# Statistics of a convolution branch nine turns earlier, Q projected from the last tile on, and w_out loaded in three pieces

## The chip, the cores and the metric

One core of one Trainium2 chip runs the whole kernel. The metric is the device time of one execution in microseconds. Below, PE is TensorE (PEld its weight loads), DVE is VectorE, ACT is ScalarE, POOL is GpSimd, and SP is the engine whose queue issues most DMAs.

## The reference, cut to what matters

One layer of an encoder block on 1024 tokens of width 1024: two branches read one RMSNorm of x, a gated depthwise convolution with 31 taps over 512 channels and an attention of 8 heads over at most 256 selected keys; their outputs, joined, go through w_out and are added to x, and a mixture of 32 experts follows.

```python
u = glu_val * jax.nn.sigmoid(glu_gate)
u = causal_depthwise_conv(u, conv_w[l], conv_b[l])
u = jax.nn.silu(layernorm(u, conv_norm_g[l], conv_norm_b[l]))
q = rope(q.reshape(B, S, N_HEADS, HEAD_DIM), positions)
k = rope(k.reshape(B, S, N_HEADS, HEAD_DIM), positions)
a = dsa_attention(q, k, v, qi, ki, wi, positions)
h = h + jnp.concatenate([u, a], axis=-1) @ w_out[l]
h = h + moe_ffn(rmsnorm(h, norm_ffn_g[l]), w_router[l], b_router[l], w_gate_up[l],
                b_gate_up[l], w_down[l], b_down[l])
```

Positions are 0 to 1023, so a tile of 128 queries sees only the keys up to its own tile. The kernel looks at the positions at run time and takes the body that is built for this ("causal" is true in all that follows). All arithmetic is fp32.

## The kernel before

Every engine has its own program, written out by hand, and semaphores tie them together; no scheduler moves anything. The stages in order: RMSNorm of x; index keys and queries; index scores and the selection of 256 keys for each token (DVE and ACT); the gated products of the convolution; the projections of V, K and Q, 8 tiles of 128 tokens each (`project`, L1566); attention; the output projection with the router (`moe_tensor`, L838 to L847); the experts (L917, L925).

**Projections.** A loop of 26 steps on PE projects V, K, Q tile by tile. Each K or Q tile is rotated by DVE (L293 to L303, semaphore `s_rotB`), turned by PE (L1574) and copied by ACT into kT or qT (`copy_tp`, L1356, and L1480; `s_tpv`). Between rotations DVE does steps of the convolution of channels 256 to 511 (`conv_steps`, L1940). `CONV_PER_ROTATION` is 4 and 3 in turn, 4 come first, and the last two follow in the attention loop (`CONV_BESIDE`).

**Channels 128 to 255** of the convolution are formed by ACT and POOL: ACT multiplies the shifted input by one tap (`second_products`, L1406 and L1411) into one of four buffers `second_prod`, and POOL issues a DMA that adds it into `conv_acc[1]` (L1757, `s_dconv`). There are 30 such products and additions. 21 products are made beside the rotations of K and Q, the other nine in the attention loop (`second_rest`). Each side waits for the other:

```python
                    if k >= 5:
                        act.wait_ge(s_dconv, 16 * (k - 4))
...
                if k >= 2:
                    pool.wait_ge(s_dconv, 16 * (k - 1))
```

**Attention.** A loop over 32 turns i, tile 7 first, four pairs of heads for each tile (`tile_of`). In turn i PE forms the logits of turn i (L1652), turns the probabilities of i - 2 (L1666) and multiplies those of i - 3 by v (L1679). DVE takes masked maxima of turn i (`maxima`, L1986, L1990) and normalises turn i - 1 (`normalise`, L1996, L1999). ACT copies the turned probabilities of i - 2 (L1493) and takes the exponentials of i (L1503). Probabilities lie in four buffers (`P_RING`). The logits of a turn wait for the maxima of the turn before, since they share a bank, or of the one before that where a tile has at most 512 keys.

**The norm of the convolution** runs inside this loop, placed by `STAT` (18): in turn STAT + 1 PE sums over channels by a product with ones (`conv_stat`, L1687, 8 matmuls), and again at STAT + 3, + 5 and + 7. The first of them waits for all of the convolution:

```python
                    if i == STAT + 1:
                        pe.wait_ge(s_pconv, TAPS - 1)
                        pe.wait_ge(s_dconv, 16 * (TAPS - 1))
                        pe.wait_ge(s_conv, (CC - 2) * TAPS)
```

DVE centres at STAT + 2 and + 4 (L2005), ACT squares at + 3 and + 6 (L1512), takes the square root at + 9 (L1534), and from + 10 on DVE inverts 1024 columns (L2011) and scales eight half channels, two in each of four turns (`scale_channels`, L2013, L2014). Behind the loop ACT takes eight sigmoids (L1541) and DVE multiplies (L2058, `s_uo`).

**w_out** (4 MB) lies where the masks of the selection and `second_prod` were, row k of it over the mask of tile k and one half of a product buffer. SP loads it whole (L1326) behind the last maximum and the last addition. Then SP waits for all eight products of `s_uo`, loads small parameters, and then x again (`x_again`, L599). The output projection does for each token tile the attention half (L838, `CC` to `KD`), then the turns of h of the tile before (L816), then the convolution half (L847). DVE adds x (L1051), and the turns of h wait for that.

Of the kernel before, what the change touches and what calls it, by code (L numbers as in the profile page):

```python
# [17 lines left out]
P = 128  # L18
SEQ = 1024
D = 1024  # L20
KD = D // P
NT = SEQ // P
# [5 lines left out]
HEADS = 8  # L28
# [27 lines left out]
CONV_BESIDE = {False: 4, True: 1}  # L56
SECOND_PRODUCTS = (1, 1, 2)
STEPS = NT * PAIRS
STAT = 18
# [31 lines left out]
def build(nc, x, positions, norm_mix_g, w_in, idx_k_norm_g, idx_k_norm_b, conv_w, conv_b,  # L91
# [3 lines left out]
    with ctx:  # L95
# [174 lines left out]
        s_wout = sem("w_out_loaded")  # L270
# [529 lines left out]
        def moe_tensor(pe):  # L800
# [30 lines left out]
            for t in range(NT + 1):  # L831
# [10 lines left out]
                if t < NT:  # L842
                    if t % 4 == 0:
                        pe.wait_ge(s_uo, CC * (1 + t // 4))
                    for n in range(2):
                        for k in range(CC):
                            last = nc.tensor.matmul(wo_banks(t)[:, n, :], mix(k, t), wout[:, k, 512 * n:512 * n + 512],  # L847
                                                    start=False, stop=(k == CC - 1))
# [426 lines left out]
        def _(sp):  # L1275
# [54 lines left out]
        def _(act):  # L1330
# [132 lines left out]
            for i in range(3 * NT + 2):  # L1463
# [6 lines left out]
                if i >= 2 and rotated(i - 2) is not None:  # L1470
                    t, r = (i - 2) % NT, rotated(i - 2)
# [12 lines left out]
            def attention(causal):  # L1484
# [30 lines left out]
                for i in range(STEPS + 5):  # L1515
# [9 lines left out]
                    if i % 2 == 0:  # L1525
                        next(second_rest, None)
# [18 lines left out]
        def _(pe):  # L1545
# [64 lines left out]
            either(pe, causal_flag, index_products)  # L1610

            pe.wait_ge(s_w["gate"], 16)
            pe.wait_ge(s_w["val"], 16)
            pe.wait_ge(s_raw, U_V)
            pe.wait_ge(s_relu, NT * HEADS)
            for i in range(2 * CC):
                m, n = i // 2, i % 2
                if i >= 2:
                    pe.wait_ge(s_gluc, 2 * (i - 1))
                for w, bank in ((wbuf[1], 4 + i % 2), (wbuf[0], i % 2)):  # L1620
                    for k in range(KD):
                        last = nc.tensor.matmul(ps[:, bank, :], w[:, k, m * P:m * P + P],  # L1622
                                                hnT[:, k, 512 * n:512 * n + 512], start=(k == 0), stop=(k == KD - 1))
                last.then_inc(s_glu, 1)
            pe.wait_ge(s_gluc, 4 * CC)
            for i in range(3 * NT + 2):
                if i % NT == 0 and i < 3 * NT:
                    pe.wait_ge(s_w["vkq"[i // NT]], 16)
                if i < 3 * NT:
                    project(U_V + i, i % NT, w_vkq[i // NT], 512)  # L1630
                if i >= 2 and rotated(i - 2) is not None:
                    r = rotated(i - 2)
                    pe.wait_ge(s_rotB, r + 1)
                    turn4(J_K + r, lambda a: rot[r % 2][:, a * P:a * P + P])
            pe.wait_ge(s_ident, 1)

            def attention(causal):
# [4 lines left out]

                def logits(i):

                    t, pair = tile_of(i), i % PAIRS
                    parts = key_parts(t, causal)
                    for n, k0, w in parts:
                        for e in range(2):
                            if n == 0 and logits_before(i, causal) >= 0:
                                pe.wait_ge(s_mx, 2 * logits_before(i, causal) + e + 1)  # L1650
                            r = HD * e
# [452 lines left out]
```

## Time and profile before

| what | us |
|---|---|
| median of 3 runs | 2405.58 |
| lowest and highest run | 2404.03, 2406.16 |
| time of the profiled execution | 2405.2 |
| its span, first to last instruction | 2403.4 |
| PE busy | 2267.3 |
| DVE busy | 1180.7 |
| ACT busy | 579.4 |
| mean granted clock of PE | 0.969 |

The profile is of one execution. Busy times are sums over the span. A time at the start of a row is counted from the first instruction. "[x <-Y]" behind a row is how long the engine stood idle before it and what released it. The granted clock is a share of full speed, so 1.00 is 2.4 GHz and 0.5 is 1.2 GHz, and values between are mixtures of both levels.

### The profile page before, as it was taken

Reading aid. Unit: us, or ns where it says so; the run is one execution under the profiler, and the core shown is the slowest. Engines: PE = TensorE matmul, PEld = TensorE weight load, DVE = VectorE, ACT = ScalarE, POOL = GpSimd, SP = SyncE. Lnnn points to the kernel's source line nnn. Section 1 sums busy time; section 2 is a strip of 40 time slices with the busy share of each in tenths; the row PEclk is TensorE's granted clock in tenths of the full one; section 3 lists DMA queues with packets and bytes.
Section 4 is the critical chain, followed back from the end, with each engine's and each line's share of the span. In section 5 each row is a group of like instructions: output and inputs, shape, how many; then the busy total and the mean of one; then the engine's idle time right before and its main releaser. Section 6 shows DMA issues by size and latency. Waiting matters only on the chain.

```text
span 2403.4 us, 39001 instructions
## 1 busy us (share of the span) xinstructions
PE 2267.3 (94%) x15618; PEld 1917.9 (80%) x15618; DVE 1180.7 (49%) x2973; ACT 579.4 (24%) x1221; POOL 564.3 (23%) x532
## 2 busy tenths in 40 slices
PE   7899999889698899999999999999999999999992
PEld 5434444465354898999999999999999999999992
DVE  6499999865534445334333433433334333343333
ACT  4268812386311111111111111111111111111112
POOL 0003512210000233323322322323223222232310
PEclk9899999899799899999999999999999999999996
DMA  6110105531421998898998988879879788796833
GB/s 184 36 36 1 71 0 88 94 59 25 143 98 73 360 363 297 307 326 304 314 311 290 319 302 308 313 270 321 288 271 326 265 305 302 254 329 241 296 129 150
DMA packets 237983, 526.84 MB, mean 219 GB/s; under 512 B 35200, under 2 KB 39680, under 8 KB 237760
## 3 DMA queue, kind: packets, MB, share of 16 engines
q1 hardware_dynamic: 207888, 449.07, 53.9%
q0 software_dynamic: 29904, 75.14, 10.8%
q8 instruction: 130, 2.13, 0.4%
q14 instruction: 61, 0.50, 0.1%
HBM read 474.48 MB, written 33.95 MB: 212 GB/s over the span
## 4 chain that ended last, share of the span: by engine, by line
PE 86%; DVE 9%; ACT 3%; issue 2%; DMA 1%; DVEq 0%; SPq 0%; ACTq 0%
PE ps L917 42%; PE ps L925 21%; PE ps L1566 7%; PE ps L1622 5%; PE ps L838 2%; PE ps L847 2%; DVE arena L1865 2%; PE ps L1652 1%; PE ps L1666 1%; PE ps L881 1%; PE ps L1679 1%; PE ps L1687 1%; ACT arena L1493 1%; DMA arena<-in_w_out 1%; DVE arena L1261 1%
## 5 line engine op out<-in xcount | busy, mean ns | idle before, releaser
L917 PE MATMUL ps<-arena 128*128 128x128 f32 (+8 forms) x8192 | 1032.6, 288 | 3.9 <-issue 3.9
L917 PEld LDWEIGHTS ps<-arena 128*128 128x128 f32 x8192 | 1015.7, 191 | 9.2 <-issue 4.0
L925 PE MATMUL ps<-arena 128*128 128x128 f32 (+8 forms) x4096 | 508.9, 286 | 0.0
L925 PEld LDWEIGHTS ps<-arena 128*128 128x128 f32 x4096 | 505.9, 191 | 0.0
L1160 DVE TENSOR_SCALAR arena<-ps,arena 128x128 f32<-128x128 f32 (+8 forms) x256 | 93.8, 367 | 560.7 <-PE ps L917 560.5
L684 POOL DMA_INDIRECT h_scratch<-arena x151 | 162.9, 1079 | 828.4 <-DVE arena L1151 797.7
L752 ACT ACTIVATE arena<-arena 128x128 f32<-128x128 f32 (+8 forms) x256 | 82.6, 323 | 957.3 <-DVE arena L1160 957.3
L1566 PE MATMUL ps<-arena 128*128 128x512 f32 (+1 forms) x640 | 239.5, 532 | 3.7 <-DVE arena L297 2.5
L1144 DVE STREAM_TRANSPOSE arena<-arena 128x320 f32<-128x320 f32 (+2 forms) x128 | 62.7, 491 | 338.2 <-ACT arena L761 337.6
L666 POOL DMA_INDIRECT arena<-xn_scratch,arena x151 | 144.7, 958 | 326.1 <-DVE arena L1002 228.4
L1566 PEld LDWEIGHTS ps<-arena 128*128 128x128 f32 x640 | 110.5, 192 | 118.2 <-issue 112.9
L676 POOL DMA_INDIRECT arena<-h_scratch,arena x151 | 146.4, 970 | 197.9 <-DMA h_scratch<-arena 161.3
L761 ACT ACTIVATE arena<-ps,arena 128x128 f32<-128x128 f32 (+8 forms) x256 | 94.0, 380 | 398.7 <-PE ps L925 398.7
L1622 PE MATMUL ps<-arena 128*128 128x512 f32 x256 | 111.8, 599 | 3.7 <-ACT arena L1423 3.7
L1622 PEld LDWEIGHTS ps<-arena 128*128 128x128 f32 x256 | 49.2, 193 | 66.2 <-issue 66.2
L1880 DVE TENSOR_SCALAR_CACHE_REDUCE arena<-arena 128x384 bf16<-128x384 f32 (+4 forms) x130 | 98.8, 816 | 1.2
L1166 DVE TENSOR_TENSOR arena<-arena 128x128 f32<-128x128 f32 (+8 forms) x256 | 79.2, 309 | 31.3 <-ACT arena L752 2.4
L1162 DVE TENSOR_SCALAR arena<-ps,arena 128x128 f32<-128x128 f32 (+8 forms) x256 | 91.6, 358 | 0.0
L1106 DVE STREAM_TRANSPOSE arena<-arena 128x256 f32<-128x256 f32 x151 | 82.7, 609 | 13.3 <-DMA arena<-xn_scratch,arena 13.3
L1168 DVE SCALAR_TENSOR_TENSOR arena<-arena 128x128 f32<-128x128 f32 (+8 forms) x256 | 79.2, 309 | 8.9
L1757 POOL DMA_DIRECT2D arena<-arena x30 | 36.5, 1218 | 191.8 <-ACT arena L1411 101.1
L1740 POOL TENSOR_TENSOR arena<-arena 128x1024 f32<-128x1024 f32 x30 | 60.7, 2024 | 63.9 <-ACT arena L1397 40.9
(283 smaller groups left out, 1758.0 us busy)
## 6 DMA issues: line engine op xcount, KB each, us to landing
arena<-in_w_gate_up SPq DMA_DIRECT2D x126, 2048.0 KB, 14.6
arena<-in_w_down SPq DMA_DIRECT2D x32, 4096.0 KB, 16.0
arena<-arena POOLq DMA_DIRECT2D x30, 512.0 KB, 5.0
arena<-in_w_in SPq DMA_DIRECT2D x6, 2048.0 KB, 8.1
arena<-in_x SPq DMA_DIRECT2D x16, 512.0 KB, 6.3
xn_scratch<-arena SPq DMA_DIRECT2D x9, 512.0 KB, 2.6
h_scratch<-arena SPq DMA_DIRECT2D x9, 512.0 KB, 3.6
arena<-in_w_out SPq DMA_DIRECT2D x1, 4096.0 KB, 12.9
```

The lines of the kernel that those rows point to most:

```text
L666: nc.gpsimd.indirect_dma_start(xg[:, i, :], None, x_quarters, bass.IndirectOffsetOnAxis(slot_idx[it.slot][:, i:i + 1], 0)).then_inc(s_gat, 16)
L676: nc.gpsimd.indirect_dma_start(h_rows[:, i, :], None, h_quarters, bass.IndirectOffsetOnAxis(slot_idx[it.slot][:, i:i + 1], 0)).then_inc(s_ ...
L684: nc.gpsimd.indirect_dma_start(h_quarters, bass.IndirectOffsetOnAxis(slot_idx[it.slot][:, i:i + 1], 0), h_rows[:, i, :], None).then_inc(s_ ...
L761: nc.scalar.activation(yT[:, f % 4, 0:it.width], ps[:, 3 + f % 4, 0:it.width], ACT.Identity, bias=biasdT[:, f, place]).then_inc(s_yT, 1)
L917: last = nc.tensor.matmul(ps[:, j % 3, a * CAP:a * CAP + w], w_gu[j // 4][:, k, a, c:c + P], xgT[:, k, 0:w], start=(k == 0), stop=(k == KD ...
L925: return nc.tensor.matmul(ps[:, 3 + f % 4, 0:w], w_dn[it.down][:, k, P * f:P * f + P], hT[:, k, 0:w], start=(k == 0), stop=(k == FJ - 1))
L1106: V.transpose(xgT[:, :, 32 * i:32 * i + 32], xg[:, i, :].rearrange("p (b j) -> p j b", j=KD)).then_inc(s_xgT, 1)
L1160: V.tensor_scalar(gmin[:, 0:w], ps[:, j % 3, 0:w], biasT[:, j, place], LIMIT, ALU.add, ALU.min).then_inc(s_glm, 1)
L1162: V.tensor_scalar(umin[:, 0:w], ps[:, j % 3, CAP:CAP + w], biasT[:, FJ + j, place], LIMIT + 1.0, ALU.add, ALU.min).then_inc(s_glm, 1)
L1566: last = nc.tensor.matmul(ps[:, u % 2, 0:n], hnT[:, k, t * P:t * P + P], w[:, k, 0:n], start=(k == 0), stop=(k == KD - 1))
L1622: last = nc.tensor.matmul(ps[:, bank, :], w[:, k, m * P:m * P + P], hnT[:, k, 512 * n:512 * n + 512], start=(k == 0), stop=(k == KD - 1))
L1880: V.tensor_scalar((ranks.bitcast(BF16), selg)[t % 2][:, 0:w], score[:, t, 0:w], bits[:, t:t + 1], None, ALU.is_lt, ALU.add, accum_out=coun ...
```

## The change

1. Q is projected, rotated, turned and copied from tile 7 down to tile 0 (`tile_projected`), on all engines. K and V keep their order.
2. The logits of turn 0 go to banks 4 to 7 and are issued in the last but one step of the projection loop, behind a wait for the copy of the first Q tile. For this PE's index products, projections and attention are one body under one branch.
3. `STAT` is 9 instead of 18, so the statistics stand in turns 10, 12, 14 and 16, the centring in 11 and 13, the square root in 18, and the inverse and the scaling in turns 19 to 22. ACT makes one of the nine remaining products in every turn (0 to 8) instead of every second.
4. Behind the last rotation DVE does no convolution steps; the five that remain are done one each in turns 1 to 5.
5. w_out is loaded in three pieces: the attention half behind maximum 32 and the last addition, rows 1 to 3 of the convolution half behind maximum 56, row 0 behind the last. PE waits for the latter two only before its first convolution half, whose rows it takes in falling order.

```diff
-CONV_BESIDE = {False: 4, True: 1}
+CONV_BESIDE = {False: 7, True: 1}
-STAT = 18
+STAT = 9
...
+        def tile_projected(i):
+
+            return i % NT if i < 2 * NT else NT - 1 - i % NT
...
         def logit_bank(i, e, causal):
 
-            return 2 * e + (i % 2 if keys_of(tile_of(i), causal) <= 512 else 0)
+            return 2 * e + (4 if i == 0 else i % 2 if keys_of(tile_of(i), causal) <= 512 else 0)
 
         def logits_before(i, causal):
 
-            return i - 2 if i and keys_of(tile_of(i - 1), causal) <= 512 else i - 1
+            return -1 if i < 2 else i - 2 if keys_of(tile_of(i - 1), causal) <= 512 else i - 1
...
                     if t % 4 == 0:
                         pe.wait_ge(s_uo, CC * (1 + t // 4))
+                    if t == 0:
+                        pe.wait_ge(s_woutc, 32)
                     for n in range(2):
-                        for k in range(CC):
+                        for k in reversed(range(CC)):
...
-            sp.wait_ge(s_mx, NT * HEADS)
+            wout_src = w_out[0].rearrange("(k p) n -> p k n", p=P)
+            sp.wait_ge(s_mx, 2 * PAIRS * (NT - CC))
             sp.wait_ge(s_dconv, 16 * (TAPS - 1))
-            sp.dma_start(wout, w_out[0].rearrange("(k p) n -> p k n", p=P)).then_inc(s_wout, 16)
+            sp.dma_start(wout[:, CC:KD, :], wout_src[:, CC:KD, :]).then_inc(s_wout, 16)
+            sp.wait_ge(s_mx, 2 * PAIRS * (NT - 1))
+            sp.dma_start(wout[:, 1:CC, :], wout_src[:, 1:CC, :]).then_inc(s_woutc, 16)
+            sp.wait_ge(s_mx, 2 * PAIRS * NT)
+            sp.dma_start(wout[:, 0:1, :], wout_src[:, 0:1, :]).then_inc(s_woutc, 16)
             moe_sync(sp)
...
-                    t, r = (i - 2) % NT, rotated(i - 2)
+                    t, r = tile_projected(i - 2), rotated(i - 2)
...
-                    if i % 2 == 0:
-                        next(second_rest, None)
+                    next(second_rest, None)
...
+            def projections(causal):
...
-                    project(U_V + i, i % NT, w_vkq[i // NT], 512)
+                        project(U_V + i, tile_projected(i), w_vkq[i // NT], 512)
...
+                    if i == 3 * NT:
+                        pe.wait_ge(s_tpv, J_K + NT + 1)
+                        logits(0, causal)
...
-                    if i < STEPS:
-                        logits(i)
+                    if 1 <= i < STEPS:
+                        logits(i, causal)
...
-            either(pe, causal_flag, attention)
+            def index_to_attention(causal):
+                index_products(causal)
+                projections(causal)
+                attention(causal)
+
+            either(pe, causal_flag, index_to_attention)
...
-                    rotate(V, link, ps[:, r % 2, :], rot[r % 2], r % NT, (s_qkr, r + 1)).then_inc(s_rotB, 1)
-                    for _ in range(CONV_PER_ROTATION[causal][r % 2]):
-                        next(conv, None)
+                    rotate(V, link, ps[:, r % 2, :], rot[r % 2], tile_projected(NT + r), (s_qkr, r + 1)).then_inc(s_rotB, 1)
+                    if r < 2 * NT - 1:
+                        for _ in range(CONV_PER_ROTATION[causal][r % 2]):
+                            next(conv, None)
...
-                    if i < STAT:
+                    if 1 <= i < STAT:
```

On PE, at the end of the projections and the start of attention (L1566 projects, L1574 turns Q, L1652 logits, L1666 turns probabilities), before:

```order
L1566 MATMUL ps<-arena 128x512 x8
L1574 MATMUL ps<-arena 128x128 x4
L1566 MATMUL ps<-arena 128x512 x8
L1574 MATMUL ps<-arena 128x128 x12
L323 COMPARE_AND_BRANCH
L1652 MATMUL ps<-arena 128x512 x12
L1666 MATMUL ps<-arena 128x128 x16
```

and now (L1577, L1585, L1630, L1680 are the same four):

```order
L1585 MATMUL ps<-arena 128x128 x4
L1577 MATMUL ps<-arena 128x512 x8
L1585 MATMUL ps<-arena 128x128 x8
L1630 MATMUL ps<-arena 128x512 x4
L1585 MATMUL ps<-arena 128x128 x4
L1630 MATMUL ps<-arena 128x512 x8
L1680 MATMUL ps<-arena 128x128 x16
```

Four matmuls of logits (eight records in the trace, which has two for each fp32 matmul) stand ahead of the last turn of Q now, and no branch is left in between.

On PE, around the first statistic (L1687 before), in turns 18 to 20:

```order
L1652 MATMUL ps<-arena 128x512 x2
L1666 MATMUL ps<-arena 128x128 x8
L1679 MATMUL ps<-arena 64x128 x10
L1652 MATMUL ps<-arena 128x512 x2
L1666 MATMUL ps<-arena 128x128 x8
L1679 MATMUL ps<-arena 64x128 x8
L1687 MATMUL ps<-arena 128x512 x4
L1652 MATMUL ps<-arena 128x384 x2
L1666 MATMUL ps<-arena 128x128 x8
```

and now (L1701 is the statistic, L1693 the product with v), in turns 9 to 11:

```order
L1630 MATMUL ps<-arena 128x512 x2
L1630 MATMUL ps<-arena 128x256 x2
L1680 MATMUL ps<-arena 128x128 x14
L1693 MATMUL ps<-arena 64x128 x14
L1630 MATMUL ps<-arena 128x512 x2
L1630 MATMUL ps<-arena 128x256 x2
L1680 MATMUL ps<-arena 128x128 x12
L1693 MATMUL ps<-arena 64x128 x14
L1701 MATMUL ps<-arena 128x512 x4
L1630 MATMUL ps<-arena 128x512 x2
```

The statistic moved from a tile with 512 keys (four turns of probabilities for a head) to one with 768.

On DVE, around the inverse of the standard deviations (L2011 before, L1986 maxima, L1999 normalisation), in turns 28 and 29:

```order
L1996 RECIPROCAL arena<-arena 128x2
L1999 TENSOR_SCALAR arena<-arena 128x256 x2
L2011 RECIPROCAL arena<-arena 128x1024
L2013 TENSOR_TENSOR arena<-arena 128x512
L2014 TENSOR_SCALAR arena<-arena 128x512
L2013 TENSOR_TENSOR arena<-arena 128x512
L2014 TENSOR_SCALAR arena<-arena 128x512
L1986 ISA arena<-ps,arena 128x128
L1986 ISA arena 128x1
L1986 ISA arena<-ps,arena 128x128
```

and now (L2031, L2006, L2019), in turns 19 and 20:

```order
L2016 RECIPROCAL arena<-arena 128x2
L2019 TENSOR_SCALAR arena<-arena 128x512 x2
L2031 RECIPROCAL arena<-arena 128x1024
L2033 TENSOR_TENSOR arena<-arena 128x512
L2034 TENSOR_SCALAR arena<-arena 128x512
L2033 TENSOR_TENSOR arena<-arena 128x512
L2034 TENSOR_SCALAR arena<-arena 128x512
L2006 ISA arena<-ps,arena 128x384
L2006 ISA arena 128x1
L2006 ISA arena<-ps,arena 128x384
```

The maxima that follow the inverse are of 384 columns now instead of 128.

## Rows read from the trace of the kernel before

**Rows 1.** Page, the span
```profile
span 2403.4 us, 39001 instructions
```

**Rows 2.** Busy time by stretch (us; instructions), then TensorE clock, DMA share, GB/s
```profile
453.00:478.00 25.00, 17.31 (x53) 8.10 (x51) 18.72 (x30) 12.88 (x19) 5.56 (x5) 0.66 0.50 87
478.00:526.00 48.00, 43.28 (x425) 31.02 (x424) 30.33 (x66) 38.98 (x74) 6.72 (x6) 1.00 0.39 67
603.00:627.00 24.00, 10.27 (x60) 6.04 (x56) 20.28 (x46) 10.07 (x32) 0.00 (x0) 0.55 0.17 59
```

**Rows 3.** Timeline of PE: start, us, line, tiles, count [idle before <-releaser]
```profile
453.12 1.04 PE L1574 MATMUL ps<-arena 128*128 128x128 f32 x8
456.25 0.66 PE L1574 MATMUL ps<-arena 128*128 128x128 f32 x4 [2.09 <-DVE arena L303]
460.69 3.78 PE L1652 MATMUL ps<-arena 64*128 64x512 f32 x8 [3.79 <-issue]
```

**Rows 4.** Timeline of ACT, the first turned probabilities
```profile
476.42 1.08 ACT L1493 ACTIVATE arena<-ps 128x512 f32<-128x512 f32 x2 [1.57 <-PE ps L1666]
```

**Rows 5.** Timeline of POOL, accumulating DMAs 3, 17, 24 and 30
```profile
375.32 1.19 POOL L1757 DMA_DIRECT2D arena<-arena  x1 [6.07 <-ACT arena L1411]
...
453.09 1.20 POOL L1757 DMA_DIRECT2D arena<-arena  x1 [4.34 <-DMA arena<-arena]
...
495.78 1.30 POOL L1757 DMA_DIRECT2D arena<-arena  x1 [4.80 <-DMA arena<-arena]
...
557.46 1.20 POOL L1757 DMA_DIRECT2D arena<-arena  x1 [8.19 <-ACT arena L1411]
```

**Rows 6.** Source view of L1757, from issue to landing
```profile
DMA to landing us min/median/max: 5.0/5.0/6.7
```

**Rows 7.** Timeline of PE: logits of passes 11, 19, 23, 29, one statistic
```profile
525.77 1.56 PE L1652 MATMUL ps<-arena 64*128 64x512 f32 x8
...
563.03 1.13 PE L1652 MATMUL ps<-arena 64*128 64x512 f32 x4
...
566.14 3.70 PE L1687 MATMUL ps<-arena 128*128 128x512 f32 x8
...
581.86 0.92 PE L1652 MATMUL ps<-arena 64*128 64x384 f32 x4
...
603.05 0.49 PE L1652 MATMUL ps<-arena 64*128 64x128 f32 x4
```

**Rows 8.** Timeline of DVE: a pass of tile 3, then the scaling of channels
```profile
560.97 0.69 DVE L1986 CUSTOM_DVE_ANT_0 arena<-ps,arena 128x512 f32<-128x512 f32 x1 [1.66 <-PE ps L1652]
...
562.58 0.88 DVE L1999 TENSOR_SCALAR arena<-arena 128x512 f32<-128x512 f32 x2
...
605.00 6.55 DVE L2011 RECIPROCAL arena<-arena 128x1024 f32<-128x1024 f32 x1 [1.50 <-ACT arena L1534]
611.59 0.69 DVE L2013 TENSOR_TENSOR arena<-arena 128x512 f32<-128x512 f32 x1
612.32 0.55 DVE L2014 TENSOR_SCALAR arena<-arena 128x512 f32<-128x512 f32 x1
```

**Rows 9.** Timeline of PE, the last product with v
```profile
625.83 1.13 PE L1679 MATMUL ps<-arena 128*64 128x128 f32 x8
```

**Rows 10.** Chain of waits in order of time: start, us, what
```profile
621.63 12.87 DMA arena<-in_w_out
634.55 9.59 PE ps L838 x16
644.14 6.87 PE ps L847 x16
...
657.88 0.87 PE ps L816 x8
```

**Rows 11.** Timeline of SP's queue, the residual loaded again
```profile
645.59 1.40 SPq L599 DMA_DIRECT2D arena<-in_x  x3
```

**Rows 12.** Timeline of DVE, the first residual sum
```profile
652.08 1.22 DVE L1051 TENSOR_TENSOR arena<-ps,arena 128x1024 f32<-128x1024 f32 x1 [0.56 <-DMA arena<-in_x]
```

More of the change, by code:

```diff
@@ L269, in build @@
         s_ident = sem("identity_bf16")
-        s_wout = sem("w_out_loaded")
+        s_wout = sem("w_out_of_attention_loaded")
+        s_woutc = sem("w_out_of_convolution_loaded")
         s_kis = sem("eps_ready")
@@ L1608, in index_products @@
                                 mm.then_inc(s_idx, 1)
[L1610 to L1629, printed above, removed]
-                    project(U_V + i, i % NT, w_vkq[i // NT], 512)
[L1631 to L1634, printed above, removed]
@@ L1635, in _, with logits @@
-            pe.wait_ge(s_ident, 1)
+            def logits(i, causal):
+                t, pair = tile_of(i), i % PAIRS
+                parts = key_parts(t, causal)
+                for n, k0, w in parts:
+                    for e in range(2):
+                        if n == 0 and logits_before(i, causal) >= 0:
+                            pe.wait_ge(s_mx, 2 * logits_before(i, causal) + e + 1)
+                        r = HD * e
+                        mm = nc.tensor.matmul(ps[:, logit_bank(i, e, causal) + n, 0:w], qT[r:r + HD, pair, t * P:t * P + P],
+                                              kT[r:r + HD, pair, k0:k0 + w], start=True, stop=True)
+                        if n == len(parts) - 1:
+                            mm.then_inc(s_la, 1)
@@ new lines, in projections @@
+            def projections(causal):
+                pe.wait_ge(s_w["gate"], 16)
+                pe.wait_ge(s_w["val"], 16)
+                pe.wait_ge(s_raw, U_V)
+                pe.wait_ge(s_relu, NT * HEADS)
+                for i in range(2 * CC):
+                    m, n = i // 2, i % 2
+                    if i >= 2:
+                        pe.wait_ge(s_gluc, 2 * (i - 1))
+                    for w, bank in ((wbuf[1], 4 + i % 2), (wbuf[0], i % 2)):
+                        for k in range(KD):
+                            last = nc.tensor.matmul(ps[:, bank, :], w[:, k, m * P:m * P + P],
+                                                    hnT[:, k, 512 * n:512 * n + 512], start=(k == 0), stop=(k == KD - 1))
+                    last.then_inc(s_glu, 1)
+                pe.wait_ge(s_gluc, 4 * CC)
+                for i in range(3 * NT + 2):
+                    if i % NT == 0 and i < 3 * NT:
+                        pe.wait_ge(s_w["vkq"[i // NT]], 16)
+                    if i < 3 * NT:
+                        project(U_V + i, tile_projected(i), w_vkq[i // NT], 512)
+                    if i >= 2 and rotated(i - 2) is not None:
+                        r = rotated(i - 2)
+                        pe.wait_ge(s_rotB, r + 1)
+                        turn4(J_K + r, lambda a: rot[r % 2][:, a * P:a * P + P])
+                    if i == 3 * NT:
+                        pe.wait_ge(s_tpv, J_K + NT + 1)
+                        logits(0, causal)
+                pe.wait_ge(s_ident, 1)
@@ L1641, in attention @@
                 pe.wait_ge(s_qkr, 2 * NT)
[L1643 to L1651, printed above, removed]
-                            mm = nc.tensor.matmul(ps[:, logit_bank(i, e, causal) + n, 0:w], qT[r:r + HD, pair, t * P:t * P + P],
-                                                  kT[r:r + HD, pair, k0:k0 + w], start=True, stop=True)
-                            if n == len(parts) - 1:
-                                mm.then_inc(s_la, 1)
                 def turn_probs(i):
```

2 lines of the change are left out of this document (1 added, 1 removed).

## The prediction

> **What bounds the kernel now.** I read the page first. The whole execution is a chain on TensorE (PE) of 2403.4 us [rows 1]; the profiled execution's own time is 2405.2 us, 1.8 us lie around the span, and 2405.2 is 0.4 us below the median 2405.58 of the runs. Everything after 660 us (the tail of the output projection, the experts) is untouched by the change, so only about 450 to 660 us matter. Then I read busy time by stretch [rows 2]: from 478 to 526 us PE is busy 43.3 of 48 us at full clock; the two bad places are the start of the softmax (453 to 478, clock 0.66) and its end (603 to 627, PE busy 10.3 of 24 us, clock 0.55, VectorE 20.3 of 24). The timelines say why.
>
> At the start PE's last turns of Q end at 456.9 and the first logits begin at 460.69, at low clock [rows 3]; ScalarE copies the first turned probabilities at 476.42 [rows 4].
>
> At the end, PE waits for VectorE: a reciprocal of 6.55 us at 605.00 and the scaling behind it [rows 8]. Then w_out is issued at 621.63, behind the last maximum, and takes 12.87 us, though PE is through with v at 625.83 + 1.13 = 626.96 [rows 9, 10]. I call that end E.
>
> I number the turns of the attention loop "passes" 0 to 31, four pairs of heads for each tile, tile 7 first.
>
> **Part 1, Q from the last tile and the early first logits.** The eight logits instructions of pass 0 move into the 2.09 us in which PE waits for the last rotation [rows 3], on banks 4 to 7 that nothing else holds. At full clock they take 1.6 to 1.8 us (those of pass 11 take 1.56 [rows 7]), so the last turn of Q still starts near 456.25. The branch between projections and attention goes too. VectorE can take the first maxima at about 456.2, since three convolution steps are moved from behind its last rotation to passes 1 to 5, where PE's latency covers them. Up to 8 or 10 us can be won here. I book **nothing**, because of part 2: whatever is won, between 0 and 10 us, ends at a wait in pass 10.
>
> **Part 2, the statistics nine passes earlier.** The first sum over channels in pass 10 (pass 19 before) waits for all 30 additions into conv_acc[1]. Those are POOL's accumulating DMAs, each waiting for the one before. The 17th is issued at 453.09 and the 24th at 495.78 [rows 5], seven intervals of 6.10 us on average; the fourteen from the third at 375.32 to the 17th are 5.55 each. One takes 5.0 us to land, at most 6.7 [rows 6]. ScalarE can't push them: its products have a ring of four buffers, so product 22 + i of pass i waits for DMA 18 + i. In the kernel before, the last six wait for ScalarE's every-second-pass products (495.78 to 557.46 [rows 5]); now they wait only for each other. Six more intervals follow the 24th. I take three of 6.1, while VectorE normalises, and three of 5.55, while it stands still: 34.95. DMA 30 is issued at 530.7 and lands at **535.7**; bounds 495.78 + 33.3 + 5.0 = 534.1 and 495.78 + 36.6 + 5.0 = 537.4 (539.1 with the landing of 6.7).
>
> Of these DMAs the Trainium skill, page "SBUF — State Buffer", section "Who interferes with whom", says that a VectorE instruction in a two-port mode, which fp32 tensor_scalar can enter, holds a port that GpSimd needs, GpSimd's descriptors for a DMA included. The longer intervals beside normalisation agree with it; by it alone all six would be 6.1, which is 1.7 us on top.
>
> PE leaves pass 10 between 515.8 and 525.8 (pass 11 starts at 525.77 before [rows 7]; 10 us is the most that part 1 brings), in any case ahead of 534.1. So it stands idle 8 to 20 us and drops to low clock, as after 460.69 and before w_out. The statistic costs 3.70 us at full clock [rows 7]. After the w_out wait, sixteen matmuls took 9.59 instead of 6.87 [rows 10]; I take these 2.7 us (bounds 0 and 6, the latter for two such stretches). Pass 11 starts at 535.7 + 3.7 + 2.7 = 542.1, **16.3 us later** than before.
>
> Passes 11 to 18 took 563.03 − 525.77 = 37.3 us and get three statistics: **+11.1**. The centring and the squares beside them are covered: PE is held by the statistics meanwhile, and ScalarE has no more products.
>
> Passes 19 to 28 took 603.05 − 563.03 = 40.0 us with four statistics (14.8), so 25.2 bare [rows 7]. Now VectorE's reciprocal and scaling fall into passes 19 to 22: 6.55 + 8 × (0.69 + 0.55) = 16.5 us [rows 8]. A pass of tile 3 keeps VectorE busy from 560.97 to 563.46, 2.5 us; with smaller tiles behind, I estimate 9.2 for four. Together 25.7. PE's own four passes are 581.86 − 563.03 − 7.4 = 11.4 us [rows 7]. The overrun is 14.3; PE is under 1 us ahead of its need of normalised probabilities (a turn of pass i is wanted two passes later), so 13.5 us are exposed (bounds 7, one pass more of slack and the reciprocal alone, and 16.5). ScalarE's table switches for the square root hide behind it. 25.2 + 13.5 = 38.7: **−1.3**.
>
> From pass 29 to E it took 626.96 − 603.05 = 23.9 us. The 16.5 us of VectorE's work leave: 7.4 is the floor. The chain logits, maximum, exponential, turn, copy, product remains for the last passes; I take 10 (ceiling 13): **−13.9**.
>
> So E moves by 16.3 + 11.1 − 1.3 − 13.9 = **+12.2 us**.
>
> **Part 3, w_out in three pieces.** The attention half is issued once maximum 32 and DMA 30 are there (pass 16), three channel rows in pass 28, the last (512 KB) behind the last maximum. That last one needs a few us, and PE has sixteen matmuls of the attention half first (6.87 to 9.59 us). The 7.6 us from E to 634.55 go, and up to 2.7 of clock. But SP's queue still waits for the eighth sigmoid product before anything else, so the residual tiles are issued as before, 645.59 − 626.96 = 18.6 us behind E [rows 11], and the first sum starts, released by that load, at 652.08, which is E + 25.1 [rows 12]. The next transposes, at 657.88 or E + 30.9 before [rows 10], can't start before E + 25.1 + 1.2 = E + 26.3. **−4.6** of the 7.6; bounds −2 and −7.6. From there on the rest runs as before.
>
> **Sum:** +12.2 − 4.6 = **+7.6 us**. 2405.2 + 7.6 = 2412.8 for the profiled execution, 2413.2 against the median.
>
> **Rivals.** (a) *Faster, 2400.* VectorE's 16.5 us are the one thing moved out of a stretch where it is the bound into one where it idles (30.3 busy of 48 us in 478 to 526 [rows 2]). If PE runs far enough ahead in passes 19 to 22 to cover them, 13.5 us go: 2399.7. It speaks for it that stretches behind 526 have idle VectorE time (1.66 us ahead of the maxima of 560.97 [rows 8]); against it, that this is less than the 4.1 us added per pass, and that PE wants the normalised probabilities of a pass only two passes later. It decides from about 1 us exposed downward for "faster", from 6 us for "not slower". (b) *No difference, 2406.* The chain of DMAs runs at 5.55 throughout (−1.6), the clock does not fall at the wait (−2.7), and the load of the residual is quicker without w_out just ahead of it, so that the end gives 7.6 (−3): 7.6 − 7.3 = +0.3. (c) *Slower still, 2421.* The intervals stay 6.1 (+1.7), the clock stays low longer, and again after VectorE's block, as in 453 to 478 where three groups of logits ran at 0.66 (+6): 7.6 + 7.7 = 15.3. The Trainium skill, "TensorE: Matmul & The Clock Gate", section "Why this matters for your kernels", warns against idle gaps between bursts, which speaks for (c). (d) That the first logits don't come early is possible (a copy or code loading holds them); it has no price, as pass 10 waits anyway, and counts with the forecast.
>
> **How the numbers follow.** Forecast 0.48, (a) 0.17, (b) 0.22, (c) 0.13. A measurement here can tell about 0.2%, 4.8 us, from no change. The forecast's own spread (534.1 to 539.1, clock 0 to 6, VectorE 7 to 16.5, tail 7.4 to 13, end −2 to −7.6) is about 2407 to 2420, mostly above 2410.4. Faster than 2400.8: 0.18; between 2400.8 and 2410.4: 0.27; slower: 0.55. The range 2400 to 2422 leaves out 2 in 10.
>
> **What would show it.** Right: PE idle for 8 us or more in pass 10, released by the DMA into conv_acc, at about 536 us; additions back to back at 5.5 to 6.1 us to the 30th; VectorE without a gap from the reciprocal on and PE waiting for normalised probabilities in passes 21 to 23; no such wait at the end; PE's first transposes of h released by the residual's load. Wrong: a wait in pass 10 under 5 us, or PE waits of less than 7 us in passes 19 to 23.

## The result and the profile after

| what | before | after |
|---|---|---|
| median of 20 runs each, us | 2405.59 | 2411.18 |
| ratio, 95% interval | | 1.0025 [1.0018, 1.0031] |
| profiled execution, us | 2405.2 | 2411.68 |
| its span, us | 2403.4 | 2409.8 |

The change costs 5.6 us (4.3 to 7.5 by the interval); the prediction had slower, by 7.6. One run of the experiment wout_residual_alone below, 2999.73 us at a granted clock of 0.742, is in a slower state and is left out of its median.

Busy time and PE's granted clock in stretches of the changed kernel (columns: stretch, length, PE, PEld, DVE, ACT, POOL busy with the number of instructions, clock, DMA share, GB/s):

```profile
453.00:478.00 25.00, 16.77 (x64) 7.94 (x62) 16.96 (x30) 16.58 (x24) 4.80 (x4) 0.80 0.56 96
523.00:539.00 16.00, 5.93 (x14) 2.40 (x10) 0.00 (x0) 1.60 (x5) 2.09 (x2) 0.68 0.38 66
590.00:627.00 37.00, 26.63 (x228) 17.80 (x228) 33.77 (x97) 24.99 (x66) 0.00 (x0) 0.91 0.02 3
603.00:627.00 24.00, 19.64 (x166) 13.45 (x168) 21.78 (x82) 16.33 (x50) 0.00 (x0) 0.86 0.03 4
```

The last row answers to the last of [rows 2]: PE is busy for 19.6 of the 24 us where it was busy for 10.3. The second row is new: 16 us in which PE is busy for 5.9 and DVE not at all. PE's timeline from the early logits to the first turns of h:

```profile
454.24 1.04 PE L1585 MATMUL ps<-arena 128*128 128x128 f32 x8
455.21 1.99 PE L1630 MATMUL ps<-arena 64*128 64x512 f32 x8
457.36 0.66 PE L1585 MATMUL ps<-arena 128*128 128x128 f32 x4 [0.17 <-DVE arena L304]
459.65 3.57 PE L1630 MATMUL ps<-arena 64*128 64x512 f32 x8 [1.63 <-issue]
...
521.52 1.75 PE L1693 MATMUL ps<-arena 128*64 128x128 f32 x28
533.35 6.19 PE L1701 MATMUL ps<-arena 128*128 128x512 f32 x8 [10.07 <-issue]
539.47 1.56 PE L1630 MATMUL ps<-arena 64*128 64x512 f32 x8
...
575.10 0.74 PE L1680 MATMUL ps<-arena 128*128 128x128 f32 x5 [2.01 <-ACT arena L1505]
577.94 4.40 PE L1701 MATMUL ps<-arena 128*128 128x512 f32 x8
...
590.00 1.13 PE L1630 MATMUL ps<-arena 64*128 64x512 f32 x4
...
604.51 1.97 PE L1680 MATMUL ps<-arena 128*128 128x128 f32 x8 [5.58 <-DVE arena L2019]
...
633.75 0.88 PE L1693 MATMUL ps<-arena 128*64 128x128 f32 x8
635.41 7.11 PE L843 MATMUL ps<-arena 128*128 128x512 f32 x16 [0.79 <-ACT arena L1531]
...
661.01 1.74 PE L821 MATMUL ps<-arena 128*128 128x128 f32 x8 [4.76 <-DVE arena L1058]
```

Eight records of logits (455.21) stand in the wait for the last rotation, as intended. In pass 10 PE leaves its products with v at 523.3 and stands for 10.07 us; the releaser "issue" names no cause, but POOL's timeline does: the 30th addition is issued at 528.22, such a DMA lands 5.0 us after its issue in the median, and PE starts at 533.35. The statistic then takes 6.19 us instead of 3.70. POOL's additions 17, 18, 19 and 30:

```profile
455.48 1.20 POOL L1776 DMA_DIRECT2D arena<-arena  x1 [4.34 <-DMA arena<-arena]
461.02 1.20 POOL L1776 DMA_DIRECT2D arena<-arena  x1 [4.34 <-DMA arena<-arena]
466.94 1.20 POOL L1776 DMA_DIRECT2D arena<-arena  x1 [4.72 <-DMA arena<-arena]
...
528.22 1.20 POOL L1776 DMA_DIRECT2D arena<-arena  x1 [4.33 <-DMA arena<-arena]
```

DVE's timeline: the inverse now stands in pass 19 (it was in pass 28, at 605.00 [rows 8]), and the first residual sum still waits for x. The first line, a normalisation, is needed further down.

```profile
465.97 1.42 DVE L2019 TENSOR_SCALAR arena<-arena 128x1024 f32<-128x1024 f32 x2
...
593.68 6.54 DVE L2031 RECIPROCAL arena<-arena 128x1024 f32<-128x1024 f32 x1
...
659.73 1.23 DVE L1058 TENSOR_TENSOR arena<-ps,arena 128x1024 f32<-128x1024 f32 x1 [0.36 <-DMA arena<-in_x]
```

**A common ruler.** Executions differ by up to 2.4 us in when they reach attention: the last but one group of turns of Q (454.24 above, 453.12 in [rows 3]) starts between 452.8 and 455.3 in all thirteen profiles (before, after and the eleven experiments below), without order among the variants. From the last turns of h to the end of the span it is 1637.7 to 1639.7 us in all of them. So I measure each profile from the start T of that group of turns: to ScalarE's first copy of turned probabilities (C); to E, the end of the last product with v; from E to the first turns of h (H); from there to the last turns of h (765.53 before, 770.57 after). All in us; the last column is the median minus that of the kernel before on the same chip.

| kernel | T to C | T to E | E to H | H to last h | T to last h | median, its own before |
|---|---|---|---|---|---|---|
| before | 23.3 | 173.8 | 30.8 | 107.8 | 312.4 | |
| after | 18.8 | 180.4 | 26.4 | 109.6 | 316.3 | +5.6 |
| stat18 | 19.1 | 169.8 | 26.4 | 107.9 | 304.1 | -6.2 |
| stat12 | 18.8 | 169.3 | 26.5 | 110.1 | 305.8 | -6.7 |
| no_inverse | 19.4 | 175.1 | 26.3 | 109.2 | 310.6 | -1.3 |
| residual_first | 19.3 | 181.1 | 23.0 | 107.9 | 312.0 | -0.1 |
| wout_alone | 21.5 | 172.6 | 27.5 | 109.6 | 309.6 | -0.4 |
| first_logits_alone | 15.8 | 166.6 | 31.9 | 107.8 | 306.3 | -5.7 |
| stat18_alternate | 15.8 | 166.7 | 26.6 | 109.6 | 302.9 | -8.8 |
| stat12_residual_first | 18.4 | 169.4 | 23.0 | 107.9 | 300.2 | -9.9 |
| wout_residual_alone | 21.5 | 172.6 | 23.8 | 107.9 | 304.2 | -6.1 |
| late_products | 13.4 | 163.2 | 22.8 | 107.9 | 293.9 | -16.4 |
| late_products_split | 15.9 | 166.6 | 23.0 | 107.9 | 297.5 | -13.7 |

Each row is one execution, so differences of 1 to 2 us between rows can be scatter. Two kernels with the start of the kernel before (wout_alone, wout_residual_alone) both have 21.5 and 172.6: in the profiled execution of before, C came 1.8 us and E 1.2 us later than in them. Against its own before the change moves the last turns of h by +3.9 from T. Against 172.6 it moves E by +7.8, and the stretch behind gives 2.6 back (30.8 + 107.8 against 26.4 + 109.6): +5.2. The medians say +5.6; which of the two starts is the usual one isn't settled.

### The profile page after: what moved, and what is told of

Read it like the earlier page. It is cut to its first block, busy times and chain, and to the rows that moved or that the text cites. A ratio compares the mean times of both kernels' runs of the same rounds, so it can differ in the third digit from the quotient of the medians.

```text
span 2409.8 us, 39003 instructions
## 1 busy us (share of the span) xinstructions
PE 2268.8 (94%) x15618; PEld 1921.6 (80%) x15618; DVE 1179.0 (49%) x2973; ACT 578.8 (24%) x1221; POOL 561.2 (23%) x532
## 4 chain that ended last, share of the span: by engine, by line
PE 81%; DVE 9%; DMA 4%; issue 3%; ACT 2%; SPq 0%; DVEq 0%; POOLq 0%; ACTq 0%
PE ps L924 42%; PE ps L932 21%; PE ps L1647 5%; PE ps L1577 4%; DMA arena<-arena 4%; DVE arena L1884 2%; PE ps L854 2%; PE ps L843 2%; PE ps L1693 1%; PE ps L1680 1%; PE ps L1630 1%; PE ps L888 1%; PE ps L1701 1%; DVE arena L1268 1%; DMA arena<-in_x 0%
## 5 line engine op out<-in xcount | busy, mean ns | idle before, releaser
L1577 PE MATMUL ps<-arena 128*128 128x512 f32 (+1 forms) x640 | 239.6, 532 | 3.7 <-DVE arena L298 2.6
L1577 PEld LDWEIGHTS ps<-arena 128*128 128x128 f32 x640 | 110.4, 191 | 118.4 <-issue 113.0
L1113 DVE STREAM_TRANSPOSE arena<-arena 128x256 f32<-128x256 f32 x151 | 82.7, 609 | 15.8 <-DMA arena<-xn_scratch,arena 15.7
L2006 DVE CUSTOM_DVE_ANT_0 arena<-ps,arena 128x1024 f32<-128x1024 f32 (+7 forms) x64 | 46.0, 755 | 61.7 <-PE ps L1630 61.5
## 6 DMA issues: line engine op xcount, KB each, us to landing
arena<-in_w_gate_up SPq DMA_DIRECT2D x4, 1024.0 KB, 10.3
```

Source lines behind the costliest of these rows:

```text
L1113: V.transpose(xgT[:, :, 32 * i:32 * i + 32], xg[:, i, :].rearrange("p (b j) -> p j b", j=KD)).then_inc(s_xgT, 1)
L1577: last = nc.tensor.matmul(ps[:, u % 2, 0:n], hnT[:, k, t * P:t * P + P], w[:, k, 0:n], start=(k == 0), stop=(k == KD - 1))
```

## The experiments

Each kernel's time is a median against the kernel before on the same chip: 2405.41 for stat18, stat12, no_inverse and residual_first; 2405.98 for wout_residual_alone, late_products and late_products_split; 2405.68 for the other four.

**The statistics back to pass 19.** Theory: the wait in pass 10 is the loss, and the rest of the change is a gain.

```diff
-STAT = 9
+STAT = 18
```

> The changed kernel with STAT back at 18 (the norm's place of before), all else of the change kept. Theory: the wait for the addition chain in pass 10 is what costs. It goes; the start keeps 3 to 4 us, because products in every pass still queue behind the additions; the norm's VectorE work is back at the end, where it costs what it cost before; the end keeps its 4.5 us. So about 2405.6 - 3.4 - 4.5 = 2397.7, ratio 0.997, 13 us below the changed kernel. Rival: the order of Q, the one branch or the three pieces of w_out cost; then it is no faster than before.

Measured 2399.2, ratio 0.9971 [0.9959, 0.9983], as the theory had it; the rival (no faster than before) falls. With the statistics back in their place, the rest of the change is a gain of 6.2 us. PE's largest wait at the end comes back, behind the inverse (normalisation L2019):

```profile
611.91 0.69 PE L1680 MATMUL ps<-arena 128*128 128x128 f32 x2 [8.10 <-DVE arena L2019]
```

**The statistics at pass 13**, which PE reaches once the 30th addition has landed.

```diff
-STAT = 9
+STAT = 12
```

> The changed kernel with STAT = 12 instead of 9. Theory: without its wait PE ends pass 13 at 523.3 + 5.2 + 4.95 + 4.95 = 538.4 us, behind the landing of the last addition (533.3), so 10.1 us of waiting and 2.5 us of low clock go, and 1 to 2 us come back because VectorE's scaling falls into shorter passes: 2411.2 - 11 = 2400, ratio 0.998. Rival: the additions are late because of other work in those passes, so that the last lands later too and a wait of 5 us or more stays: 2406 or more.

Measured 2398.73, ratio 0.9973 [0.9963, 0.9984]; the rival (late additions, a wait of 5 us or more) falls. The 30th addition is issued at 527.95 in this profile. The first statistic starts without a wait, at full clock, and PE's waits for DVE stand elsewhere:

```profile
537.82 3.70 PE L1701 MATMUL ps<-arena 128*128 128x512 f32 x8
...
591.84 0.89 PE L1693 MATMUL ps<-arena 128*64 128x128 f32 x12 [2.58 <-ACT arena L1531]
...
598.72 1.54 PE L1680 MATMUL ps<-arena 128*128 128x128 f32 x6 [4.83 <-DVE arena L2019]
...
606.87 0.70 PE L1680 MATMUL ps<-arena 128*128 128x128 f32 x4 [1.72 <-DVE arena L2019]
...
610.84 0.70 PE L1680 MATMUL ps<-arena 128*128 128x128 f32 x4 [1.83 <-DVE arena L2019]
```

T to E is 169.3 here and 169.8 with STAT 18: the 8.10 us at the end have become 4.83 + 1.72 + 1.83 in the middle. The two medians are not apart either. So the aim of part 2, an inverse that costs less in an earlier pass, shows no gain at this place; pass 10 added a wait on top.

**The inverse left out**, in place. This kernel leaves out the reciprocal of the 1024 standard deviations.

```diff
-                    link(V.reciprocal(flat_std, flat_std))
```

> The changed kernel without the inverse of the standard deviations (1024 columns, 6.54 us on VectorE); the channels are multiplied by the deviations instead, so this part of the norm is left out. Theory: VectorE is the bound in passes 19 to 22, so all 6.54 us and 1 to 2 us of low clock behind the wait of 5.58 go: 2403.5, ratio 0.999. Rival (a) of the prediction: PE's passes cover the norm's VectorE work, nothing moves: 2411.

Measured 2404.16, ratio 0.9995 [0.9986, 1.0004]: 7.0 us less than the changed kernel (about 4 to 10 by the two intervals) for 6.54 us of DVE. By the ruler T to the last h falls by 5.7. Other values leave the stretch behind alone: it is 1639.0 us here and 1639.2 in the changed kernel. So all or most of the inverse is exposed, and rival (a), that PE's own work covers it, falls. PE's wait of 5.58 becomes 1.15:

```profile
602.68 0.88 PE L1680 MATMUL ps<-arena 128*128 128x128 f32 x6 [1.15 <-DVE arena L2019]
```

**The residual tiles first.** SP issues x and two gains ahead of its wait for the eighth sigmoid product; these four lines and the wait for `s_pv` go out further down.

```diff
+                sp.wait_ge(s_pv, STEPS)
+                sp.dma_start(gain2, norm_ffn_g[0].partition_broadcast(P)).then_inc(s_par, 16)
+                sp.dma_start(gainf, norm_final_g.partition_broadcast(P)).then_inc(s_par, 16)
+                for t in range(3):
+                    sp.dma_start(x_again[t], x_t[t]).then_inc(s_xr[t], 16)
                 sp.wait_ge(s_uo, 2 * CC)
```

> The changed kernel with the loads of x and of the two gains moved ahead of the wait for the eight sigmoid products in SP's queue. Theory: the 4.76 us in which PE waits for the first residual sum go, and with them 1.8 us of low clock behind: 2411.2 - 6.5 = 2404.7, ratio 0.9995. Rival: the sum then waits for something as late (the small parameters, which VectorE wants first; the sigmoid products), so at most 1.5 us go: 2409.7 or more.

Measured 2405.29, ratio 0.9999 [0.999, 1.0008], 5.9 us less than the changed kernel, where the theory had 6.5 and the rival at most 1.5; E to H falls by 3.4 and H to the last h by 1.7. The first residual sum starts at 656.32 instead of 659.73; what DVE waits for ahead of it is now the small parameters (12.41 us, released by the load of b_router). PE's wait ahead of the turns of h shrinks from 4.76:

```profile
657.60 1.09 PE L821 MATMUL ps<-arena 128*128 128x128 f32 x8 [1.40 <-DVE arena L1058]
```

**w_out in three pieces alone**, on the kernel before: its lines of the change and nothing else (the two semaphores, PE's wait, the falling order and SP's three loads).

```diff
-            sp.wait_ge(s_mx, NT * HEADS)
+            sp.wait_ge(s_mx, 2 * PAIRS * (NT - CC))
...
+            sp.dma_start(wout[:, 0:1, :], wout_src[:, 0:1, :]).then_inc(s_woutc, 16)
```

> The kernel before with w_out in three pieces and nothing else. Theory: the wait for w_out at the end of attention goes, but the turns of h still wait for the residual load, which SP issues behind the eighth product of s_uo; they start at E + 26.3 instead of E + 30.9 (-4.6), and the idle time now just ahead of them costs some low clock (+1.8 as measured in the changed kernel): 2405.4 - 2.8 = 2402.6, ratio 0.9988. In the profile L838 directly behind E at about 7 us, the first turns of h released by DVE's residual sum. Rival: the residual load is quicker without w_out ahead of it, and the whole 7.6 goes: 2397.8, ratio 0.9968. Second rival: nothing (2405.4), since the end was bound by the residual alone.

Measured 2405.3, ratio 0.9998 [0.9989, 1.0007]. The 0.9988 of the theory is just outside the interval, and the 0.9968 of the first rival far outside; the time is that of the second rival (nothing). By itself this part is worth nothing that the medians can tell. Its timeline of PE behind E (626.18; L839, L850 and L817 are its attention half, convolution half and turns of h):

```profile
626.97 8.73 PE L839 MATMUL ps<-arena 128*128 128x512 f32 x16 [0.79 <-ACT arena L1527]
635.54 7.03 PE L850 MATMUL ps<-arena 128*128 128x512 f32 x16
642.41 7.03 PE L839 MATMUL ps<-arena 128*128 128x512 f32 x16
653.69 1.57 PE L817 MATMUL ps<-arena 128*128 128x128 f32 x8 [4.25 <-DVE arena L1054]
655.05 8.28 PE L850 MATMUL ps<-arena 128*128 128x512 f32 x16
```

The wait for w_out (7.59, the gap between [rows 9] and [rows 10]) is gone. A wait of 4.25 for the first residual sum has come in its place, where the kernel before has none (its turns of h at 657.71 start without a wait), and the sums behind it take 8.28 instead of 7.03. E to the last h is 137.1 against 138.6, 1.5 us less.

**w_out in three pieces, and the residual first**, on the kernel before: both edits above.

> The kernel before with w_out in three pieces and the residual tiles issued ahead of the wait for the eighth product. Theory: w_out alone gave nothing because the idle time moved from ahead of the first attention half to ahead of the first turns of h, where it costs the clock again; with the residual there too, turns of h start at E + 23.0 instead of E + 30.8 and the stretch behind runs at full clock (107.8 us to the last turns of h): 2405.5 - 7.8 = 2397.7, ratio 0.9968. Rival: something else behind E takes the gain (sigmoids, router), and it stays at 2403 to 2405, ratio above 0.999.

Measured 2399.91, ratio 0.9975 [0.9964, 0.9986]: the 0.9968 of the theory is inside the interval, the rival's 0.999 is not. PE's wait ahead of the turns of h is 0.37:

```profile
650.84 1.09 PE L817 MATMUL ps<-arena 128*128 128x128 f32 x8 [0.37 <-DVE arena L1054]
```

Now the end yields 6.9 us by the ruler (131.7 against 138.6) and 6.1 by the medians. The second wait stands right behind the first, and removing both pays where removing the first alone hardly does. The residual first alone, on the kernel before, was not run; since PE has no wait ahead of its turns of h there, I expect nothing of it.

**Q from the last tile on and the early logits alone**, on the kernel before: points 1, 2 and 4 of the change.

```diff
+                    if i == 3 * NT:
+                        pe.wait_ge(s_tpv, J_K + NT + 1)
+                        logits(0, causal)
...
-                    if i < STEPS:
-                        logits(i)
+                    if 1 <= i < STEPS:
+                        logits(i, causal)
```

> The kernel before with Q from the last tile on, the one branch, the early logits of turn 0 and the moved convolution steps; STAT stays 18, ACT's products stay in every second turn and w_out is loaded whole. Theory: the start yields 6 to 8 us here, and only 3.4 in the changed kernel because ACT has a product for every turn, each waiting for an addition (0.95, 1.01 and 2.15 us ahead of L1423), in front of the copies: 2405.4 - 7 = 2398.4, ratio 0.9971; the first turned copies at about 469.5 instead of 476.4. Rival: the products do not matter and the start yields 3.4: 2402.0, ratio 0.9986. Second rival: the early logits yield nothing without the rest: 2405.4.

Measured 2399.97, ratio 0.9979 [0.997, 0.9988]: 5.7 us. The interval holds the 0.9971 of the theory and the 0.9986 of the first rival; only the second rival (nothing) falls by it. For the theory speaks the profile: ScalarE's first copy stands at 469.24, where it had 469.5. T to C is 15.8, against 21.5 in the two kernels with the start of before and 23.3 in the profile of before itself.

**The products in every second pass.** The kernel stat18 with ACT's products placed as before.

```diff
-                    next(second_rest, None)
+                    if i % 2 == 0:
+                        next(second_rest, None)
```

> The changed kernel with STAT 18 and ACT's products in every second turn as before. Theory: the gate of the products goes from the start, worth about 3.6 us on top of the kernel with STAT 18 (2399.2): 2395.6, ratio 0.9959. Rival: the products cost the start nothing: 2399.2, ratio 0.9974.

Measured 2396.91, ratio 0.9966 [0.9952, 0.9979]. T to C is 15.8, T to E 166.7, 3.1 less than stat18; behind E 1.9 us are lost to low clock. Theory (0.9959) and rival (0.9974) are both inside the interval, and the 2.3 us between the two medians are not clear of noise. The point rests on the profiles. What stands in the way with a product in every pass is in ACT's timeline of the changed kernel: products (L1423) that wait for an addition, ahead of the exponentials (L1515) and the first copy (L1505).

```profile
460.51 1.15 ACT L1423 ACTIVATE arena<-arena 128x1024 f32<-128x1024 f32 x1 [0.95 <-DMA arena<-arena]
...
466.43 1.15 ACT L1423 ACTIVATE arena<-arena 128x1024 f32<-128x1024 f32 x1 [1.01 <-DMA arena<-arena]
...
471.99 1.15 ACT L1423 ACTIVATE arena<-arena 128x1024 f32<-128x1024 f32 x1 [2.15 <-DMA arena<-arena]
473.05 1.06 ACT L1505 ACTIVATE arena<-ps 128x512 f32<-128x512 f32 x2
```

**Both repairs together**: STAT 12 and the residual first, on the changed kernel.

> The changed kernel with STAT 12 and the residual tiles (and two gains) issued ahead of the wait for the eighth product of s_uo. Theory: both gains add, as one lies at the wait in pass 10 and the other behind E: 2398.7 - 5.9 = 2392.8, ratio 0.9948; no wait for an addition ahead of the first statistic, and under 2 us idle ahead of the first turns of h. Rival: with an earlier E the residual load or the sigmoids end last again, and only half is given: 2395.7, ratio 0.996.

Measured 2395.83, ratio 0.9954 [0.994, 0.9967]. The median is the rival's; the theory's 0.9948 is inside the interval too, and both expected waits are as stated (first statistic at 538.34 with none, 1.33 us ahead of the turns of h). By the ruler E to the last h fell by the full 5.7. How much of the gains adds up is not settled by this run.

**The products two passes later.** In turn 0 and 1 ACT makes none; the additions don't need them yet, since they have a backlog.

```diff
-                    next(second_rest, None)
+                    if i >= 2:
+                        next(second_rest, None)
```

(on top of STAT 12 and the residual first)

> The changed kernel with STAT 12, the residual tiles first, and ACT's nine products in turns 2 to 10 instead of 0 to 8. Theory: at the start ACT no longer waits for additions in front of the copies, the first turned copies come 15.8 us behind the last but one group of turns instead of 18.4 to 19.1, and the chain of additions (limited by its own 5.55 us) does not notice; so 3 us less than with the products in turns 0 to 8 (2395.8): 2392.8, ratio 0.9947 to 0.994. Rival: the additions start to wait for ACT, PE waits for the 30th ahead of the first statistic in pass 13 and the 3 us are lost there: 2395.8, ratio 0.9954 or worse.

Measured **2389.62**, ratio 0.9934 [0.992, 0.9948], the fastest kernel here, 16.4 us under before. No addition waits for ACT, so the rival's condition is absent. The 30th addition is issued at 526.96, and PE waits for it 0.57 us:

```profile
532.26 3.67 PE L1702 MATMUL ps<-arena 128*128 128x512 f32 x8 [0.57 <-issue]
```

The kernel with both repairs, 2395.83, is 6.2 us slower, more than the 3 us of the theory, but the intervals of the two ratios overlap. The profile is of the fastest of the five runs, 2387.04, and in it a part is clock: the logits of passes 1 and 2 took

```profile
458.25 1.99 PE L1631 MATMUL ps<-arena 64*128 64x512 f32 x8 [1.63 <-issue]
461.62 3.12 PE L1631 MATMUL ps<-arena 64*128 64x512 f32 x8 [1.39 <-DVE arena L2007]
```

and T to C 13.4, where late_products_split, with the same start, shows

```profile
460.28 3.08 PE L1631 MATMUL ps<-arena 64*128 64x512 f32 x8 [1.64 <-issue]
464.71 4.92 PE L1631 MATMUL ps<-arena 64*128 64x512 f32 x8 [1.35 <-DVE arena L2007]
```

and 15.9. So about 2.4 us of this profile are the luck of one execution; the median is 2.6 us above it.

**The inverse in two halves**, the second two passes later.

```diff
-                    link(V.reciprocal(flat_std, flat_std))
                     for i in range(2 * CC):
+                        if i % CC == 0:
+                            link(V.reciprocal(lrstd[:, i // CC, :], lrstd[:, i // CC, :]))
```

> As late_products, with the reciprocal of 1024 columns in two halves, the second two turns later. Theory: VectorE has no gap from the reciprocal to the end of the scaling, so its sum over those turns decides, not the block of 6.5 us: same as late_products within 1 us. Rival: PE waits for the block, which half the block would halve: 2 to 3 us less than late_products, and the largest wait for DVE L2019 falls from about 5 us to about 2.

Measured 2392.3, ratio 0.9941 [0.9927, 0.9954]. The rival (2 to 3 us faster) falls: it is no faster, and PE still has a wait of 5.01 us for L2020 (normalisation), at 604.75 instead of one of 5.37 at 593.13. That the median is 2.7 us above late_products, where the theory had within 1, is within the intervals. This agrees with the theory that the sum of DVE's work decides, not the block; it is shown only so far as splitting brought nothing.

## Why the prediction came out as it did

The sign and the three waits that the prediction rests on were right: PE stands idle for 10.07 us in pass 10 until the last addition lands; DVE has no gap from the inverse at 593.68 to 620 us, with PE waiting for normalised probabilities; the turns of h wait for the residual sum. The sizes were off at these steps (from T, so that the 1.1 us by which this execution reached T later are out):

| step | predicted | measured | from |
|---|---|---|---|
| start of pass 11 | +16.3 | +12.6 | (539.47 - 454.24) - (525.77 - 453.12) |
| passes 11 to 18 | +11.1 | +13.3 | 590.00 - 539.47 = 50.5, was 37.3 |
| passes 19 to 28 | -1.3 | -2.7 | 37.3, was 40.0 |
| pass 29 to E | -13.9 | -16.6 | 7.3, was 23.9 |
| E | +12.2 | +6.6 | sum |
| E to turns of h | -4.6 | -4.4 | 26.4, was 30.8 |
| low clock behind them | 0 | +1.7 | 109.6, was 107.8 |

- **The addition intervals, mis-sized.** From the 17th addition to the 30th I took 77.6 us (seven of 6.10 and 34.95 for six). It is 72.7 us for 13 (455.48 to 528.22), 5.60 each, with DVE normalising beside them all the way to pass 10: 4.9 less. Against T the 17th comes 1.3 us later than in before, behind one interval of 6.90 (431.91 to 438.81). Together that is the 3.6 us by which the landing came early. The Trainium skill, "SBUF — State Buffer", "Who interferes with whom", says that a DVE instruction in a two-port mode and GpSimd block each other for the whole instruction. One interval agrees: that from the 18th to the 19th addition is 5.92 to 6.17 us in all ten kernels with the early logits, and in the changed kernel the normalisation at 465.97 stands across 466.56, when the 19th was due. But among the 13 intervals only one more, 5.76, is above 5.6, though DVE normalises beside most of them, and the 6.90 stands in the projections, where nothing is normalised. In before five of the seven between the 17th and the 24th are 5.9 to 6.8. What makes those long stays open.
- **Clock after the wait, nearly right**: 6.19 - 3.70 = 2.5, predicted 2.7. The warning of the Trainium skill, "TensorE: Matmul & The Clock Gate", "Why this matters for your kernels", against idle gaps between bursts of matmuls is borne out here: the clock is 0.68 in 523 to 539. But the logits at 539.47 take 1.56 us as at full clock, so the low clock did not last as rival (c) wanted.
- **Passes 11 to 18, mis-sized by 2.2**, where I called the squares beside the statistics covered. ACT's four squares (L1524, 2.18 us from 572.29) stand ahead of the copy for which PE waits 2.01 us at 575.10 instead of the usual 0.67. The product with v behind it takes 2.25 instead of 1.31 and the statistic 4.40 instead of 3.70: 3.0 together. The passes are otherwise 0.6 shorter than in before, where single small waits stand, and each statistic costs 3.64 net.
- **Passes 19 to 28 and the tail, mis-sized by 1.4 and 2.7**: the tail runs at the floor of 7.4 that I had worked out; the 2.6 us above it that I allowed for the last chain weren't needed. PE waits 1.94 + 5.58 + 0.61 + 0.51 + 1.47 = 10.1 us in passes 19 to 24 (8.6 of them up to 23), and all or most of the inverse is exposed.
- **The end, mis-sized by 1.9**: turns of h at E + 26.4 as predicted, released by the sum behind the residual's load. I put the low clock there at nothing; 4.76 us of waiting now stand ahead of the turns of h, and the stretch behind them takes 1.7 us more. So the end gives 2.7, not 4.6; on the kernel before, the w_out pieces alone give 1.5.
- **Part 1, booked at nothing, right in this kernel**: whatever came of it was swallowed in pass 10 (wait of 10.07). Alone it is 5.7 us by the medians. With a product in every pass T to C is 18.8 instead of 15.8. I had seen the ring of four that gates those products, and not that ACT waits there in front of its exponentials.
- **Rival (b), no difference**, had three terms. One came, the shorter intervals; the low clock behind the wait (2.5) and the late residual stayed, and so did the loss.
- **Luck**: that the total is off by only 2.0 us is in part luck. E came 5.6 us less late than forecast, the end gave 1.9 less, and the two profiled executions differ by another 2.4 us ahead of T and behind the last turns of h.

## What to carry to other kernels

Work may be moved earlier only as far as its slowest input allows: find the input's own chain (here thirty DMAs, each behind the one before, mostly 5.5 us apart), read off when it ends, and put the consumer behind that; three passes later the same statistics leave the change a gain of 6.7 us instead of a loss of 5.6. Where a second wait stands right behind the first, removing the first alone can give next to nothing (1.5 us of 7.6 here), because idle time and low clock move to the second; remove both. And a wait inside an engine's in-order program holds up everything behind it: products that could wait for two passes cost about 3 us in the profiles because they stood ahead of urgent copies.

## What I had not expected of the hardware

- The clock at the start of attention differs between executions, though PE's program is the same up to there: in the ten kernels with the early logits the second group took 1.99 (three times), 3.0 to 3.2 (five) or 3.6 us (two), the third 3.1 to 4.9. In late_products and late_products_split, with the same start, T to C was 13.4 and 15.9 us.
- A wait of 4.3 to 4.9 us ahead of the turns of h went with another 1.4 to 2.2 us in the stretch behind them: H to the last h is 109.2 to 110.1 in the four profiles with such a wait, and 107.8 to 107.9 in eight with 3.2 us or less. The one exception, stat18_alternate, had 2.0 us and 109.6, behind a first group of w_out sums that took 10.08 us instead of 7.11.
- Single accumulating DMAs of one chain followed the one before after 5.7 to 7.0 us instead of 5.55. Apart from the interval from the 18th to the 19th the places change from profile to profile; no run here shows why.
